# Second expert block of a two-block kernel: load order within a pair, residual placed in the result banks, output stored by columns

## The diff under test

Four things change, all in the second block (`k == 1`). The six loads of a pair are issued as gate, up, gate, up, down, down, in the first pair as in all others. The four zeroing products become float32 products of an identity with h, so that the banks start with the residual. Behind the last scatter the banks are copied to h, two by VectorE and two by ScalarE. The output is stored in four parts of 256 columns of both tiles, in place of two tiles.

```diff
--- before.py
+++ after.py
@@ -326,17 +326,20 @@
             late(hnorm[:, :], w["hgrn_norm_w_2"][0].partition_broadcast(P))
             assert n_late[0] == N_LATE
 
+            def pair_loads(k, expert):
+
+                loads = [load for u in range(PAIR[k]) for load in expert_loads(k, expert(u), PER[k] * u)]
+                return loads if k == 0 else [loads[i] for i in (0, 1, 3, 4, 2, 5)]
+
             def experts(k, first):
 
-                for u in range(PAIR[k]):
-                    for s, dst, src in expert_loads(k, u, PER[k] * u):
-                        first(s)
+                for s, dst, src in pair_loads(k, lambda u: u):
+                    first(s)
+                    sp.dma_start(dst, src).then_inc(full[s], 16)
+                with sp.Fori(1, E // PAIR[k]) as n:
+                    for s, dst, src in pair_loads(k, lambda u: n * PAIR[k] + u):
+                        sp.wait_ge(free[s], n + FREE0[k][s])
                         sp.dma_start(dst, src).then_inc(full[s], 16)
-                with sp.Fori(1, E // PAIR[k]) as n:
-                    for u in range(PAIR[k]):
-                        for s, dst, src in expert_loads(k, n * PAIR[k] + u, PER[k] * u):
-                            sp.wait_ge(free[s], n + FREE0[k][s])
-                            sp.dma_start(dst, src).then_inc(full[s], 16)
                 sp.wait_ge(sem("list"), k + 1)
                 n = sp.value_load(lst[0:1, 0:1], min_val=0, max_val=NLIST)
                 with sp.If(n > 0):
@@ -364,10 +367,11 @@
             last_use = [max(x[1] for x in middle[s::SLOTS]) for s in range(SLOTS)]
             experts(1, lambda s: sp.wait_ge(sem("dense2"), last_use[s]))
 
-            for a in range(TT):
-                sp.wait_ge(sem("moe_out"), 4 + a + 1)
-                sp.dma_start(out[0, a * P:(a + 1) * P, :], h[:, a, :]).then_inc(sem("stored"), 16)
-            sp.wait_ge(sem("stored"), 16 * TT)
+            rows_out = out[0].rearrange("(a p) n -> p a n", p=P)
+            for b, who, n in ((2, "d2_copied", 17), (0, "moe_out", 5), (3, "d2_copied", 18), (1, "moe_out", 6)):
+                sp.wait_ge(sem(who), n)
+                sp.dma_start(rows_out[:, :, T * b:T * (b + 1)], h[:, :, T * b:T * (b + 1)]).then_inc(sem("stored"), 16)
+            sp.wait_ge(sem("stored"), 16 * 4)
 
 
         @block.gpsimd
@@ -619,6 +623,7 @@
                         overlapped(2 * n + 2, n + 1, 0, (2 * n + 1, n, 3))
                     overlapped(E - 1, E // 2 - 1, 3, (E - 2, E // 2 - 1, 0))
                     leave_y(q, E - 1, E // 2 - 1, 3)
+                    after(act, k, q, "pe", "scattered", E - 1)
                 act.wait_ge(sem("list"), k + 1)
                 n = act.value_load(lst[0:1, 0:1], min_val=0, max_val=NLIST)
                 with act.If(n > 0):
@@ -629,6 +634,11 @@
                         leave_back(q, p)
                         leave_hid(q, p)
                         leave_y(q, p, p, 0)
+                        if k == 1:
+                            after(act, k, q, "pe", "scattered", p)
+                if k == 1:
+                    for b in range(2, 4):
+                        act.copy(h[:, :, T * b:T * (b + 1)], bank(b).rearrange("p (a n) -> p a n", a=TT)).then_inc(sem("d2_copied"), 1)
 
             experts(0, lambda a: act.wait_ge(sem("residual"), 3 + a))
 
@@ -1085,9 +1095,9 @@
                         leave(q, p)
                         after(dve, k, q, "pe", "scattered", p)
                 if k == 1:
-                    for a in range(TT):
-                        row = h[:, a, :].rearrange("p (t n) -> p t n", t=4)
-                        tt(row, ps[:, 0:4, 256 * a:256 * (a + 1)], row, ALU.add).then_inc(sem("moe_out"), 1)
+                    for b in range(2):
+                        dve.tensor_copy(h[:, :, T * b:T * (b + 1)], bank(b).rearrange("p (a n) -> p a n", a=TT))\
+                            .then_inc(sem("moe_out"), 1)
 
             experts(0)
 
@@ -1454,8 +1464,11 @@
 
                 nothing = zeros[:, :].bitcast(BF16)
                 for b in range(4):
-                    pe.matmul(bank(b).rearrange("p (a n) -> p a n", a=TT), nothing[:, 0:P],
-                              nothing[:, None, :].broadcast_to([P, TT, T]), start=True, stop=True)
+                    by_tile = bank(b).rearrange("p (a n) -> p a n", a=TT)
+                    if k == 0:
+                        pe.matmul(by_tile, nothing[:, 0:P], nothing[:, None, :].broadcast_to([P, TT, T]), start=True, stop=True)
+                    else:
+                        pe.matmul(by_tile, ident[:, :], h[:, :, T * b:T * (b + 1)], start=True, stop=True)
 
                 pe.wait_ge(sem("chosen"), k + 1)
                 rk = bank(5)[:, 0:64]
```

## What the kernel has to compute

```python
def hierarchical_moe(xn, w_rg, b_rg, w_re, b_re, w_gate, w_up, w_down):
    ...   # group, then two experts of it, per token: eid, gate_w
    # for each expert e and the tokens xb that chose it:
    #   hdn = silu(xb @ w_gate[e]) * (xb @ w_up[e])
    #   y   = hdn @ w_down[e], times gate_w, added to the token's row

    for l in range(DEPTH):
        ...
        x = x + mixed @ w_out[l]
        hn = rms_norm_2(x, norm2_w[l]).reshape(B * S, D)
        moe = hierarchical_moe(hn, ...)
        x = x + moe.reshape(B, S, D).astype(x.dtype)
    return x
```

## Where the time went without the edit

| | |
|---|---|
| time, median of 3 runs | 1846.32 us (1845.0 to 1850.53) |
| time of the profiled execution | 1844.79 us |
| its span | 1843.0 us |
| TensorE matmul busy | 1706.0 us (93%) |
| VectorE / ScalarE busy | 392.0 us (21%) / 266.2 us (14%) |
| read from HBM | 666.20 MB, 362 GB/s over the span |

### One profiled run, no edit

How to read it: one execution, slowest core, us unless ns; L and a number is a source line. 1 busy time by engine, 2 the same in 40 slices (tenths; PEclk the granted TensorE clock), 3 DMA queues, 4 the chain that set the end, 5 groups by cost and what they waited for, 6 DMA issues and landing times.

```text
span 1843.0 us, 28244 instructions
## 1 busy us (share of the span) xinstructions
PE 1706.0 (93%) x12028; PEld 773.0 (42%) x12028; DVE 392.0 (21%) x929; ACT 266.2 (14%) x539; POOL 28.0 (2%) x107
## 2 busy tenths in 40 slices
PE   8989999999999999999999979999989888888887
PEld 3533333333333333333232325656445555555554
DVE  2532111111211211112121112343331111111111
ACT  2311111111111111111111112130011111111111
POOL 3020000000000000000000000000000000000000
PEclk9999999999999999999999999999989999999999
DMA  9549999999999999999999967441258999999997
GB/s 306 206 149 431 427 429 428 427 430 428 427 429 428 428 429 428 428 428 429 428 429 429 428 258 279 143 137 47 95 204 367 428 430 427 428 428 429 427 429 307
DMA packets 73568, 667.73 MB, mean 362 GB/s; under 512 B 13264, under 2 KB 15072, under 8 KB 35520
## 3 DMA queue, kind: packets, MB, share of 16 engines
q1 hardware_dynamic: 70784, 664.50, 86.7%
q0 software_dynamic: 528, 1.98, 0.4%
q10 hardware_dynamic: 2224, 0.79, 0.2%
HBM read 666.20 MB, written 1.05 MB: 362 GB/s over the span
## 4 chain that ended last, share of the span: by engine, by line
PE 53%; DMA 43%; DVE 2%; SPq 1%; issue 1%; ACT 0%; DVEq 0%
DMA ring<-in_w_up 25%; PE ps L1494 21%; DMA ring<-in_w_up_experts 18%; PE ps L1685 6%; PE ps L1745 6%; PE ps L1521 4%; PE ps L1326 3%; PE ps L1479 3%; PE ps L1548 2%; PE ps L1394 2%; PE ps L1567 1%; PE ps L1504 1%; PE ps L1488 1%; SPq L339 1%; PE ps L1810 1%; DMA ring<-in_w_in 1%
## 5 line engine op out<-in xcount | busy, mean ns | idle before, releaser
L1494 PE MATMUL ps<-ring,Z 128*64 128x512 f32 x3168 | 703.2, 596 | 25.0 <-DMA ring<-in_w_up 24.3
L1494 PEld LDWEIGHTS ps<-ring,Z 128*64 128x64 f32 x3168 | 219.6, 137 | 481.3 <-issue 421.5
L1521 PE MATMUL ps<-ring,Z 128*32 128x128 f32 x4096 | 247.0, 408 | 62.7 <-DMA ring<-in_w_gate_experts 33.1
L1521 PEld LDWEIGHTS ps<-ring,Z 128*32 128x32 f32 x4096 | 148.3, 126 | 152.4 <-DMA ring<-in_w_up_experts 44.3
L980 DVE TENSOR_SCALAR Z<-ps 128x512 f32<-128x512 f32 x33 | 22.8, 692 | 420.9 <-PE ps L1494 420.9
L1479 PE MATMUL ps<-h,Z 128*32 128x256 f32 (+1 forms) x800 | 105.7, 477 | 4.2 <-DVE Z L951 4.2
L1745 PE MATMUL ps<-ring,xT 128*128 128x512 f32 (+1 forms) x256 | 105.7, 567 | 0.0
L579 ACT COPY Z<-ps 128x512 f32<-128x512 f32 (+1 forms) x65 | 31.2, 480 | 289.3 <-PE ps L1494 245.7
L982 DVE TENSOR_SCALAR Z<-ps 128x512 f32<-128x512 f32 x33 | 22.8, 692 | 235.6 <-PE ps L1494 235.6
L992 DVE TENSOR_TENSOR Z<-Z,ps 128x128 f32<-128x128 f32 x32 | 9.2, 288 | 295.2 <-ACT Z L566 295.2
L570 ACT COPY Z<-ps 128x256 f32<-128x256 f32 x65 | 24.2, 372 | 325.2 <-PE ps L1529 325.2
(11 more groups left out here) (365 smaller groups left out, 1136.2 us busy)
## 6 DMA issues: line engine op xcount, KB each, us to landing
ring<-in_w_gate SPq DMA_DIRECT2D x66, 2048.0 KB, 23.0
ring<-in_w_up SPq DMA_DIRECT2D x66, 2048.0 KB, 25.6
ring<-in_w_down SPq DMA_DIRECT2D x66, 2048.0 KB, 21.4
ring<-in_w_gate_experts SPq DMA_DIRECT2D x32, 2048.0 KB, 17.0
ring<-in_w_up_experts SPq DMA_DIRECT2D x32, 2048.0 KB, 21.5
ring<-in_w_down_experts SPq DMA_DIRECT2D x32, 2048.0 KB, 13.0
ring<-in_w_in SPq DMA_DIRECT2D x13, 2048.0 KB, 10.5
ring<-in_w_out SPq DMA_DIRECT2D x4, 2048.0 KB, 16.8
```

The costliest lines, as they stand in the source:

```text
L1494: last = pe.matmul(dst[CAP * j:CAP * (j + 1)], lhsT, rhs(j), start=start, stop=True, skip_group_check=True)
L1521: last = pe.matmul(bank(4)[CAP2 * t:CAP2 * (t + 1), P * s:P * (s + 1)], picked[:, chunk * CAP2:(chunk + 1) * CAP2], v[:, c, t:512:4], star ...
```

## Timing with the edit

New time over old: 0.9976, so close to no change.

The changed kernel takes 1843.05 us (median of 12 runs, 1839.08 to 1847.7), the kernel before in the same rounds 1846.51 us (1843.8 to 1853.42). The ratio is 0.9976, with a 95% interval of 0.9965 to 0.9987: 1.3 to 3.5 thousandths faster. The spans of the profiled executions are 1839.9 and 1843.0 us.

The account below looks back on a forecast made before the run. The prediction took the second block's expert stage as bound by weight loads at 427 to 430 GB/s, TensorE following with slack. Gains of 2.4 + 2.4 + 0.7 = 5.5 us gave 1840.8 us, range 1837.5 to 1845.

Parts of the forecast that it names:

- The sum: Whole kernel: gains of 2.4, 2.4 and 0.7 us add to 5.5 us, giving 1840.8 us.
- The outcome that was given the most weight: Whole kernel: faster by over 0.3%, chance 0.50; within 0.3% had 0.43, slower 0.07.
- The start: Second block's first expert loads: gates and ups no longer wait behind a down; shorter transfer pauses gain 2.4 us.
- a count of pauses in the transfers: Bytes after 1361: 11.5 us of pauses before, 4.2 + 4.9 after, a gain of 2.4 us.
- The end: Last pair of the second block: the last up lands earlier, TensorE sets the pace, another 2.4 us gained.
- Copying and storing: After the last scatter: copies about 1.3 us against additions' 2.36, despite ScalarE's register read and 1 KB pieces; 0.7 us gained.
- The identity products: Second block's routing: some 2.4 us of products fall into TensorE's wait for the routing chain.
- The way to a slower time: Second block's expert turns: two waiting downs run the queue dry, 0.6 us in each of fifteen turns, giving 1850 us.
- The lead of 8 us: Second block's experts: about 8 us from the last down's issue to its bytes' turn, speaking against a dry queue.

## Review

### Why the prediction was right in kind, and where its terms were off

**The main cause.** The gain comes from the order in which the loads of a pair of experts are issued (gates and ups ahead of both downs), at both ends of the second block's expert stage and not in between. From the first gate product to the last scatter the kernel before took 463.0 us and the changed one 456.7; with the new order alone, everything else as before, it took 456.6 us and the whole was 0.998 (0.997 to 0.9989) of before. With the other parts of the change alone the stage took 463.1 us and the ratio was 1.0003 (0.9994 to 1.0012). In the steady state loads arrive at 427 to 430 GB/s in either order: from the scatter of expert 5 to that of expert 29 the kernel before takes 352.5 us and the changed one 352.6.

**The sum.** The prediction had 5.5 us less, as 2.4 at the start, 2.4 at the end and 0.7 in copying and storing the result. Measured are 3.5 us between medians and a ratio of 0.9976 (0.9965 to 0.9987), 1846.5 us times which is 4.4 us less (2.4 to 6.5). The traces give 3.8 at the start, 2.5 at the end, 1.0 in the routing and minus 0.5 in copying and storing: 6.8. Direction and size were right; three of the terms weren't, and that the sum came out near is in part luck: its errors cancel in part (1.4 us too little at the start and 1.0 in the routing, 1.2 too much in copying and storing), and the whole shows less than the stages (below). The outcome that was given the most weight, faster by over 0.3%, is not the one measured either: 0.24%.

**The start, predicted 2.4 us, measured 3.8.** The mechanism was as said: the down of expert 2 can't be issued before the down of expert 0 has been used, and in the old order the third gate and its up stood behind it in the queue, while their slots were free. The term was too small. It was a count of pauses in the transfers, 11.5 us before, against 4.2 us of pause and 4.9 us for the down of expert 0, which is no longer loaded early. The rates of the changed kernel show three slices of 2.1 us at 281, 156 and 296 GB/s, which lack (148 + 273 + 133) x 2.1 / 429 = 2.7 us: a shorter pause than the 4.2. That is not the whole of it. With the new order alone, the routing as before, the gain was the same (432.12 us to the up products of expert 30 in place of 436.07), yet the pause was longer, 3.3 us in the slices of 343, 70 and 195 of its rates (1346.54 to 1430.54 us):

```profile
GB/s 0 0 0 0 0 0 0 0 0 164 382 460 406 460 406 433 437 421 429 414 437 406 437 398 367 445 414 445 421 437 343 70 195 421 414 445 414 453 414 445
```

There the count gives 11.5 - 4.9 - 3.3 = 3.3 us, and 3.95 were measured; some 0.7 us at the start stay open.

The 4.9 us for the down of expert 0 were rightly charged, but loading it early would not have bought them back. With the first pair's old order put back in the changed kernel, so that it is loaded early, the stretch to the up products of expert 30 took 433.85 us in place of 432.29, since the pauses in the transfers grew from 2.7 to 8.0 us. In the new order the last restart waits for the issue of the down of expert 3, 32.9 us after the first gate product (1409.78 - 1376.87; its issue ends at 1410.11). It was issued as long after that product in the kernel before (1407.08 - 1374.18), but there the queue still had work. A queue that has more loaded ahead of such an event only waits longer for it.

**The end, predicted 2.4 us, measured 2.5.** Right. Before, the last up products waited for a transfer that stood behind a down not needed until later; after, the last gate and up run as one piece of 7.55 us, and TensorE sets the pace. In the kernel before with only its last pair in the new order this stretch took 24.45 us in place of 26.94, the same as in the changed kernel (24.44).

**Copying and storing, predicted 0.7 us less, measured 0.5 us more.** Wrong in sign: 5.81 us from the last scatter to the end before, 6.30 after, 6.28 with banks and stores changed alone. The two additions of 2.36 us did become two pairs of copies, the last of which ends 1.9 us after the scatter and not 2.6. But the first store waits for ScalarE's first copy, and ScalarE begins 0.5 us after VectorE (1834.39 against 1833.87), behind its register read, which stands on the changed kernel's critical chain (start, us, engine's sequencer and line):

```profile
1833.65 0.29 ACTq L628
...
1833.97 0.17 ACTq L628
```

So the first store is issued 1.4 us after the scatter, where it was 1.5. And from there the stores are slower. Their rates, in the last 5.8 us of before and the last 6.3 us of after:

```profile
GB/s 0 0 0 0 0 113 0 0 0 0 0 0 0 0 0 0 367 367 395 424 452 424 282 424 424 424 424 395 395 424 424 452 339 367 29 0 0 0 0 0
```

```profile
GB/s 0 0 0 0 0 0 0 104 0 0 0 0 0 0 46 325 358 306 345 351 345 286 377 377 312 286 397 351 338 351 325 358 364 319 143 0 0 0 0 0
```

The same 1.05 MB moves at about 400 GB/s as two stores in rows of 4 KB and at about 340 as four stores in pieces of 1 KB, which is about the 0.5 us. The prediction named both, the register read and the 1 KB pieces, and gave them too little. The four issues also take 2.12 us in series, two took 1.47; which of pieces and issues weighs more wasn't tried apart.

**The identity products, predicted as hidden.** They did fit into TensorE's wait of 4.2 us, though they took 3.68 us and not 2.4:

```profile
1366.82 3.68 PE L1471 MATMUL ps<-h,ident 128*128 128x512 f32 x8
```

But hidden isn't without effect: they held up the clock. Before, TensorE had 0.76 us of work in that wait, and was granted half its speed (0.50) for the 6.6 us behind it; with the identity products it was granted 1.00 in the wait and 0.64 to 0.73 behind. The routing took 14.28 to 14.56 us in the four kernels that have them and 15.28 to 15.29 us in the four that don't. The prediction had put this effect at nothing; it is what the routing gained, 0.7 to 1.0 us. The Trainium skill, "TensorE: Matmul & The Clock Gate", section "Part 1: The HAM clock gate", has TensorE's clock go to 1.2 GHz when it has idled and to 2.4 GHz when it is busy; these rows agree.

**The way to a slower time**, two downs waiting together and the queue running dry in each of fifteen turns, did not occur: 428 to 429 GB/s throughout, but for the one dip in the first turn. The lead of 8 us that the prediction read off was enough.

**Why the whole shows less than the stages.** The stages lost 6.8 us, the medians 3.5. In the traces the difference lies in the first block, whose code is the same: the second block began at 1362.6 us in the changed kernel and at 1358.9 in the kernel before. Two things in it move that start.

One is the clock as the first experts begin. In four traces (the changed kernel, the new order alone, the new order in the last pair only, the changed kernel with its first pair in the old order) the granted clock fell to one half at 122 to 125 us and stayed there until 134 to 137 us; in two (the kernel before, and banks and stores alone) it was back by 128. The first load that waits for these products was issued at 137.6 to 138.3 us in the four and at 134.7 and 135.0 in the two; of the 3.7 us between the changed kernel's trace and that of before, 3.3 are there at that load, and as the first experts run at the full DMA rate they are not made up. With two longer zeroing products there, which keep TensorE at work, the clock stayed at 1.00 and that load was issued at 134.7 (the kernel before with them) and 132.6 (the changed one).

The other is what follows. From that load to the second block the eight traces take from 1224.2 to 1228.2 us, and not by kernel: 1224.2 in the kernel before, 1224.6 in the changed one, 1228.2 with banks and stores alone. So a difference of 3 us in one pair of traces can come from either, and one trace of each kernel doesn't give the share of each in the medians.

With the longer zeroing products in both, the changed kernel took 1838.76 us against 1845.56 for the kernel before: 6.8 us, or by their ratios to before (0.9947 and 0.9981) 6.3, give or take some 2 us. That agrees with the 6.8 us of the stages, and the 4.4 us (2.4 to 6.5) of the kernels as they are isn't clearly apart from it. Whether the new way of issuing loads, which all four have and the two have not, makes the slow clock in the first block more likely, or whether that was chance, stays open: the first block's instructions are the same, and six traces can't tell. The Trainium skill, "TensorE: Matmul & The Clock Gate", section "Part 1: The HAM clock gate", says that the number of products at the slow clock at the start of one and the same kernel varies from run to run. Of two traces here with the same products on TensorE (the kernel before, and the new order alone), one had the slow clock for 3 us and one for 13.

### What to carry to other kernels

In a stage bound by transfers through one in-order queue, the order of the loads is worth nothing in the steady state and something at its ends: ask which issue waits for a slot while those behind it could go, and which transfer stands ahead of the last one that starts a long chain of work. Look then for the one event that restarts the queue, and count what is lost from there; bytes loaded ahead of it may only make the wait for it longer (here 5.3 us more of pauses for 4.9 us loaded early). Work put into a wait of TensorE can set the clock of what follows (1.0 us of routing here). And when two kernels are compared within 0.5%, look first at where the changed code begins in each trace: here it began up to 6 us apart (1358.9 to 1365.1), with nothing changed in the instructions ahead of it.

### What the runs showed of the hardware

- TensorE's clock falls in a wait inside a stage bound by DMA, at no cost here. The new order gathers its idle time in one wait of 3.67 us and one of 1.03 per pair, where it was four of about 1 us: before, each 5 us from 1765 to 1820 us had the clock at 1.00; after, around that wait (stretch, us, busy time of TensorE and weight loads, VectorE, ScalarE, GpSimd, granted clock, DMA share, GB/s):

```profile
1765.00:1770.00 5.00, 4.96 (x83) 3.32 (x79) 0.96 (x4) 1.29 (x4) 0.00 (x0) 1.00 1.01 429
1770.00:1775.00 5.00, 1.35 (x22) 0.78 (x21) 1.06 (x5) 0.37 (x1) 0.00 (x0) 0.82 1.02 436
1775.00:1780.00 5.00, 3.99 (x69) 2.44 (x73) 0.00 (x0) 0.00 (x0) 0.00 (x0) 0.84 1.01 429
```

  The 64 products behind such a wait took 3.86 us (3.85 to 3.89 before), and the lower mean clock of the whole (0.979 against 0.992) says nothing of the time.
- A store can end on one late stream. In the changed kernel with TensorE kept at work the end took 7.77 us and not 6.3; the DMA rates of 1829 to 1836 us:

```profile
GB/s 0 0 0 0 0 0 0 0 29 310 316 334 380 310 304 363 339 340 386 351 351 304 316 339 328 339 152 18 23 23 23 23 23 23 29 6 0 0 0 0
```

  Behind the bulk some 23 GB/s go on for 1.4 us, a fifteenth or so of the rate of the bulk, as if one of the 16 engines were behind. One other of the eight traces has the same, that of the new order alone, where the end took 7.96 us. The Trainium skill, "DMA: Bandwidth & Descriptors", section "Why a DMA increments its semaphore by 16 and not by 1", says that the engines of one transfer finish independently; the row fits that, and doesn't show the engines apart.
